# Window attention of a fused block: exponentials two steps ahead of the products, heads turned in pairs, and a share of the scaling and gating on GpSimd

**Profiler page.** One profiled execution on the slowest core, in us unless ns is written; L12 is line 12 of the kernel. 1 busy time (PEld: TensorE's weight loads), 2 busy tenths in 40 slices (PEclk: granted clock), 3 DMA queues, 4 the chain that ended last, 5 costly groups with the idle time before them and its releaser, 6 DMA issues.

```text
span 2627.4 us, 36853 instructions
## 1 busy us (share of the span) xinstructions
PE 2456.8 (94%) x11506; PEld 1896.9 (72%) x11506; DVE 2214.8 (84%) x2538; ACT 1863.2 (71%) x2318; POOL 245.2 (9%) x427
## 2 busy tenths in 40 slices
PE   2999888889799999999999999999999999999987
PEld 1467755545477788888888888888887888877762
DVE  6634557836789999999999999999999999988966
ACT  2123434632278888889988988888888898888861
POOL 3000030000110000000000000000000000000006
PEclk8999989999799999999999999999999999999998
DMA  7613310031399792925973779101994666999978
GB/s 303 248 59 125 153 57 9 1 136 64 142 396 397 271 370 86 352 87 187 370 276 117 280 260 370 40 32 45 346 397 162 239 239 249 394 395 396 397 284 305
DMA packets 231200, 593.72 MB, mean 226 GB/s; under 512 B 12961, under 2 KB 14285, under 8 KB 227949
## 3 DMA queue, kind: packets, MB, share of 16 engines
q1 hardware_dynamic: 211568, 521.80, 52.9%
q0 software_dynamic: 19584, 71.31, 7.2%
HBM read 536.43 MB, written 56.64 MB: 226 GB/s over the span
## 4 chain that ended last, share of the span: by engine, by line
PE 59%; DMA 9%; DVE 6%; issue 5%; ACT 3%; SPq 2%; POOL 1%; DVEq 0%; ACTq 0%; POOLq 0%
PE PS L998 48%; DMA R<-in_b_gate_up_dram 8%; PE PS L962 4%; PE PS L689 4%; DVE Q L1773 2%; SPq L455 2%; POOL W L682 1%; PE PS L887 1%; ACT Q L1321 1%; PE PS L821 1%; ACT Q L1332 1%; PE PS L941 1%; DVE W L1648 1%; ACT W L1238 0%; ACT W L1259 0%
## 5 line engine op out<-in xcount | busy, mean ns | idle before, releaser
L998 PE MATMUL PS<-Q 128*128 128x512 f32 x4992 | 1202.5, 393 | 3.1 <-DVE Q L1773 1.2
L998 PEld LDWEIGHTS PS<-Q 128*128 128x128 f32 x4992 | 924.8, 188 | 195.6 <-issue 6.0
L1773 DVE TENSOR_TENSOR Q<-W,Q 128x1024 fp32r<-128x1024 f32 x832 | 978.4, 1220 | 42.4 <-ACT Q L1321 37.2
L1321 ACT ACTIVATE Q<-W 128x1024 fp32r<-128x1024 f32 x828 | 832.9, 1049 | 15.9 <-PE PS L998 13.9
L998 PE MATMUL PS<-more_ring,Q 128*128 128x512 f32 x2496 | 601.6, 390 | 10.3 <-DVE Q L1790 10.3
L998 PEld LDWEIGHTS PS<-more_ring,Q 128*128 128x128 f32 x2496 | 467.5, 188 | 112.4 <-DVE more_ring L1773 15.6
L1773 DVE TENSOR_TENSOR more_ring<-W,more_ring 128x1024 fp32r<-128x1024 f32 x416 | 498.3, 1220 | 2.8 <-ACT more_ring L1321 2.3
L1321 ACT ACTIVATE more_ring<-W 128x1024 fp32r<-128x1024 f32 x416 | 432.5, 1055 | 61.8 <-PE PS L998 59.3
L775 PE MATMUL PS<-Q 128*128 128x512 f32 (+1 forms) x768 | 165.3, 378 | 17.4 <-DVE Q L1498 9.7
L775 PEld LDWEIGHTS PS<-Q 128*128 128x128 f32 x768 | 137.9, 200 | 46.1 <-issue 15.1
L689 PE MATMUL PS<-ident,R 128*128 128x128 f32 x960 | 139.3, 281 | 31.0 <-DVE R L1802 10.5
(11 more groups left out here) (252 smaller groups left out, 1887.8 us busy)
## 6 DMA issues: line engine op xcount, KB each, us to landing
W<-in_w_gate_up_dram SPq DMA_DIRECT2D x256, 1024.0 KB, 14.0
W<-in_w_down_dram SPq DMA_DIRECT2D x64, 2048.0 KB, 14.5
R<-in_b_gate_up_dram SPq DMA_DIRECT2D x64, 512.0 KB, 13.2
expert_rows<-R POOLq DMA_DIRECT2D x52, 512.0 KB, 7.0
W<-in_w_ada_dram SPq DMA_DIRECT2D x24, 1024.0 KB, 7.5
expert_rows<-W SPq DMA_DIRECT2D x4, 4096.0 KB, 29.6
W<-in_w_in_dram SPq DMA_DIRECT2D x4, 2048.0 KB, 8.8
W<-in_x_dram SPq DMA_DIRECT2D x3, 2048.0 KB, 12.8
```

The costliest lines, as they stand in the source:

```text
L998: m = pe.matmul(PS[:, 2 * h + a, :], rows[:, k, :], piece[place(s)][:, a * 512:(a + 1) * 512], start=(h == 2 and k == 0 and step == 0), st ...
L1321: a.activation(hi[place(s)], raw[:, s % NS, :], ACT.Copy).then_inc(hi_done, 1 + skip)
L1773: v.tensor_tensor(lo[place(s)], raw[:, s % NS, :], hi[place(s)].bitcast(F32), ALU.subtract).then_inc(lo_done, 1 + skip)
```

**Old kernel.**

| what | value |
|---|---|
| device time, median of 3 runs | 2628.81 us |
| device time of the profiled execution | 2629.02 us |
| its span in the profile | 2627.4 us |
| TensorE matmuls busy | 2456.8 us, 94% |
| VectorE busy | 2214.8 us, 84% |
| ScalarE busy | 1863.2 us, 71% |
| GpSimd busy | 245.2 us, 9% |
| first key transposes to the first output-projection matmul | 412.9 to 553.35 us |
| granted TensorE clock, whole span | 0.976 |

**Reference program.**

```python
def window_attention(q, k, v, sink):          # 8 query heads, 2 key heads, 1024 rows, blocks of 128
...
    s = jnp.einsum('bnikgd,bnjkd->bnkgij', qb, kb).astype(jnp.float32) * (HD ** -0.5)
...
    valid = (jnp.abs(kpos - qpos) <= ATT_WINDOW) & (kpos >= 0) & (kpos < S)
    s = jnp.where(valid[None, :, None, None], s, NEG_INF)
...
    p = jax.nn.softmax(jnp.concatenate([s, sink_logit], axis=-1), axis=-1)[..., :-1]
    o = jnp.einsum('bnkgij,bnjkd->bnikgd', p.astype(v.dtype), vb)
    return o.reshape(B, S, HQ, HD)

# in hybrid_mixer, on the output of the linear attention:
    o_gla = rms_norm(o_gla, g_gla_out) * jax.nn.silu(gg.reshape(B, S, GLA_HEADS, GLA_DV))
```

**Modification.** Exponentials of step `w + 2` (before: `w + 1`) are made while step `w` is multiplied, and scores run three steps ahead (before: two). There are four score buffers instead of three. The transposes of two heads go to PSUM banks 4 and 5 and one ScalarE copy takes both out; the products of a pair follow one pair later. Of the four divisions of a step VectorE keeps two, GpSimd does the other two. GpSimd also applies the GLA factor and the gate, 512 columns each. The negated maximum comes straight from one instruction with a negated copy of the sink values, in place of two. Semaphore names and the constants' count are adapted.

```diff
@@ -98,7 +98,7 @@
         kT = R[:, 0:1024]
         qT = R[:, 1024:2048].rearrange("p (b n) -> p b n", b=2)
 
-        SCB = [W[:, o:o + 1536].rearrange("p (j n) -> p j n", j=4) for o in (4096, 5632, 14336)]
+        SCB = [b.rearrange("p (j n) -> p j n", j=4) for b in (W[:, 4096:5632], W[:, 5632:7168], W[:, 14336:15872], late[:, 0:1536])]
 
         xn2 = R[:, 8192:10240].rearrange("p (b d) -> p b d", b=2)
         h2T = R[:, 10240:11264].rearrange("p (k s) -> p k s", k=KD)
...
@@ -165,7 +165,7 @@
         KS = W[:, 4096:4608].rearrange("p (b a n) -> p b a n", b=2, a=2)
         ST = W[:, 4608:5632].rearrange("p (b h a n) -> p b h a n", b=2, h=2, a=2)
         S = W[:, 5632:6656].rearrange("p (b q a n) -> p b q a n", b=2, q=2, a=2)
-        am = sb("am", [P, 3, 6, 4])
+        am = sb("am", [P, 4, 6, 4])
         OH = route[:, 2048:3072].rearrange("p (t k e) -> p t k e", t=NT, k=TOPK)
         MK = route[:, 3072:3328].rearrange("p (t e) -> p t e", t=NT)
         LG = route[:, 3328:3584].rearrange("p (t e) -> p t e", t=NT)
...
@@ -201,7 +201,7 @@
         CEI = sb("CEI", [1, 2 * NE], I32)
         IX = sb("IX", [P, 1], I32)
         bdn = R[0:NE, 10240:11264]
-        PTv = [W[:, 7168:7552], W[:, 7552:7936]]
+        PTv = [late[:, 1536 + 768 * b:2304 + 768 * b].rearrange("p (r n) -> p r n", r=2) for b in range(2)]
         SQ = sb("SQ", [P, D], mybir.dt.bfloat16)
         XS = W[:, 4096:5120]
         osq = R[:, 2048:2560].rearrange("p (h n) -> p h n", h=HEADS)
...
@@ -600,10 +600,36 @@
                 queries_decayed(1, p)
             for h in range(6, QH + KVH):
                 rotary(h)
-            pl.nop().then_inc(rot_ready, 1)
-            for t in range(NT):
+            pl.nop().then_inc(pool_const, 1)
+
+            def normalised(w):
+
+                nn = (min(NT, w // 2 + 2) - max(0, w // 2 - 1)) * P
+                pl.wait_ge(at_d, w + 1)
+                for j in HEAD_ORDER[2:4]:
+                    sc = SCB[w % 4][:, j, 0:nn]
+                    pl.tensor_scalar(sc, sc, am[:, w % 4, 5, j:j + 1], None, ALU.mult).then_inc(at_n, 1)
+
+            def gla_scaled(t):
+                ss = st[:, 48 + 4 * (t % 2):52 + 4 * (t % 2)]
+                o = O[:, t, :].rearrange("p (h n) -> p h n", h=HEADS)
                 pl.wait_ge(og_ssq, t + 1)
-                rstd(st[:, 48:52], DV, og_rstd)
+                link(pl.tensor_scalar(ss, ss, 1.0 / DV, EPS, ALU.mult, ALU.add))
+                link(pl.tensor_tensor(ss, ss, mhalf[:, 0:HEADS], ALU.pow))
+                link(pl.tensor_tensor(o, o, ss.unsqueeze(2).broadcast_to([P, HEADS, DV]), ALU.mult))
+
+            def gla_gated(t):
+                pl.tensor_tensor(O[:, t, :], O[:, t, :], GG[:, t, :], ALU.mult).then_inc(og_ready, 1)
+
+            normalised(0)
+            for w in range(2 * NT):
+                if w + 1 < 2 * NT:
+                    normalised(w + 1)
+                if w % 2:
+                    gla_scaled(w // 2)
+                elif w:
+                    gla_gated(w // 2 - 1)
+            gla_gated(NT - 1)
             pl.iota(cols, pattern=[[1, 256]], base=0, channel_multiplier=0, allow_small_or_imprecise_dtypes=True).then_inc(pool_const, 1)
             for t in range(NT):
                 pl.wait_ge(y_ssq, t + 1)
...
@@ -856,7 +882,7 @@
 
             def queries(t):
                 if t > 1:
-                    pe.wait_ge(at_pr, 8 * t - 9)
+                    pe.wait_ge(at_pr, 4 * t - 6)
 
                 for cc in range(4):
                     m = tr(PS[:, 4, cc * P:(cc + 1) * P], AQ[:, t, cc * P:(cc + 1) * P])
...
@@ -878,38 +904,47 @@
                 t, s = divmod(w, 2)
                 lo, hi = max(0, t - 1), min(NT, t + 2)
 
-                def with_v(n):
-                    q, g = 4 * w + n, n // 2
-                    pe.wait_ge(at_pr, q + 1)
-                    if w and n % 2 == 0:
-                        pe.wait_ge(at_or, 2 * w + g - 1)
+                def turned(g):
+                    q = 2 * w + g
+                    if q:
+                        pe.wait_ge(at_pr, q)
+                    for r in range(2):
+                        pe.wait_ge(at_v if g == 0 else at_n, 2 * w + r + 1)
+                        for b in range(hi - lo):
+                            m = tr(PS[:, 4 + r, b * P:(b + 1) * P], SCB[w % 4][:, HEAD_ORDER[2 * g + r], b * P:(b + 1) * P])
+                    m.then_inc(at_p, 1)
+
+                turned(0)
+                if w:
+                    with_v(2 * w - 1)
+                turned(1)
+                with_v(2 * w)
+
+            def with_v(q):
+
+                t, g = q // 4, q % 2
+                lo, hi = max(0, t - 1), min(NT, t + 2)
+                pe.wait_ge(at_pr, q + 1)
+                if q >= 2:
+                    pe.wait_ge(at_or, q - 1)
+                for r in range(2):
                     for b in range(hi - lo):
-                        m = pe.matmul(PS[64 * (n % 2):64 * (n % 2) + 64, 6 + g, 0:P], AKV[:, lo + b, P + g * HD:P + (g + 1) * HD],
-                                      PTv[q % 2][:, b * P:(b + 1) * P], start=(b == 0), stop=(b == hi - lo - 1))
-                    if n % 2:
-                        m.then_inc(at_o, 1)
-
-                pe.wait_ge(at_n, 4 * w + 4)
-                for n, j in enumerate(HEAD_ORDER):
-                    q = 4 * w + n
-                    if q >= 2:
-                        pe.wait_ge(at_pr, q - 1)
-                    for b in range(hi - lo):
-                        m = tr(PS[:, 4 + q % 2, b * P:(b + 1) * P], SCB[w % 3][:, j, b * P:(b + 1) * P])
-                    m.then_inc(at_p, 1)
-                    if n:
-                        with_v(n - 1)
-                with_v(3)
+                        m = pe.matmul(PS[64 * r:64 * r + 64, 6 + g, 0:P], AKV[:, lo + b, P + g * HD:P + (g + 1) * HD],
+                                      PTv[q % 2][:, r, b * P:(b + 1) * P], start=(b == 0), stop=(b == hi - lo - 1))
+                m.then_inc(at_o, 1)
 
             queries(0)
             scores(0)
             scores(1)
+            queries(1)
+            scores(2)
             for w in range(2 * NT):
-                if w + 2 < 2 * NT:
-                    if w % 2 == 0:
-                        queries(w // 2 + 1)
-                    scores(w + 2)
+                if w + 3 < 2 * NT:
+                    if w % 2:
+                        queries((w + 3) // 2)
+                    scores(w + 3)
                 products(w)
+            with_v(4 * NT - 1)
 
             for t in range(NT):
                 pe.wait_ge(og_ready, t + 1)
...
@@ -1234,10 +1269,10 @@
             def exponential(w, j):
                 a.wait_ge(at_m, w + 1)
                 if j < 4:
-                    sc = SCB[w % 3][:, j, 0:width(w)]
-                    a.activation(sc, sc, ACT.Exp, bias=am[:, w % 3, 1, j:j + 1], accum_out=am[:, w % 3, 2, j:j + 1]).then_inc(at_e, 1)
+                    sc = SCB[w % 4][:, j, 0:width(w)]
+                    a.activation(sc, sc, ACT.Exp, bias=am[:, w % 4, 1, j:j + 1], accum_out=am[:, w % 4, 2, j:j + 1]).then_inc(at_e, 1)
                 else:
-                    a.activation(am[:, w % 3, 4, :], am[:, w % 3, 3, :], ACT.Exp).then_inc(at_e, 1)
+                    a.activation(am[:, w % 4, 4, :], am[:, w % 4, 3, :], ACT.Exp).then_inc(at_e, 1)
 
             def outputs(w, g):
                 a.wait_ge(at_o, 2 * w + g + 1)
...
@@ -1247,23 +1282,22 @@
             queries(0)
             for j in range(5):
                 exponential(0, j)
+            queries(1)
+            for j in range(5):
+                exponential(1, j)
             for w in range(2 * NT):
-                if w % 2 == 0 and w + 2 < 2 * NT:
-                    queries(w // 2 + 1)
-                for r in range(4):
-                    q = 4 * w + r
+                if w % 2 and w + 3 < 2 * NT:
+                    queries((w + 3) // 2)
+                for g in range(2):
+                    q = 2 * w + g
                     a.wait_ge(at_p, q + 1)
-                    if q >= 2:
-
-                        a.wait_ge(at_o, q // 2)
-                    a.activation(PTv[q % 2][:, 0:width(w)], PS[:, 4 + q % 2, 0:width(w)], ACT.Copy).then_inc(at_pr, 1)
-                    if w + 1 < 2 * NT:
-                        exponential(w + 1, r)
-                    if r == 3:
-                        outputs(w, 0)
-                if w + 1 < 2 * NT:
-                    exponential(w + 1, 4)
-                outputs(w, 1)
+                    a.activation(PTv[q % 2][:, :, 0:width(w)], PS[:, 4:6, 0:width(w)], ACT.Copy).then_inc(at_pr, 1)
+                    if w + 2 < 2 * NT:
+                        for j in range(2 * g, 2 * g + 2 + g):
+                            exponential(w + 2, j)
+                    if q:
+                        outputs((q - 1) // 2, (q - 1) % 2)
+            outputs(2 * NT - 1, 1)
             for t in range(NT):
                 a.wait_ge(og_T, t + 1)
```

(74 more changed lines are left out.)

**Outcome.** Run time went down by 1.0%.

The changed kernel took 2599.84 us (median of 4 runs, 2598.06 to 2606.82) against 2628.36 us for the kernel before in the same rounds: ratio 0.9896, 95% interval 0.9876 to 0.9915.

What follows compares the result with a forecast made beforehand. TensorE and VectorE, almost full, wait on each other in a ring. About 12 us of waits and 4 at the end, less 3.5 at the start, plus 1 to 2 for semaphores, give about 14: 2615.0 us, range 2607 to 2624.

Steps and rivals of the forecast that it cites:

- That the launch moves by what the attention moves: Whole launch: the experts lie outside the change, so the launch time shifts only by what the attention shifts, about 14 us.
- What TensorE has to give, taken as the recorded waits: Attention stage, TensorE: waits for divisions (6.3 us) and most of those for copies (6.9 us) go, about 12 us.
- The wait for the queries' copy: Attention stage, TensorE: its 8.1 us wait for turned queries stays, since their copy now queues behind exponentials too.
- Exponentials two steps ahead as the part that removes the ring: Attention steps: exponentials leave the ring, so TensorE's 6.3 us of waits for divisions should go.
- the ring: Attention steps: TensorE and VectorE wait on each other through copy, exponentials of the next step, division and transposes.
- That VectorE no longer limits: Attention, two steps: VectorE loses divisions (1.6 us), gating (1.4) and small operations (0.3); about 11.2 of 16 us remain.
- GpSimd's price: Attention, two steps: a 384-column division costs at most 1 us; GpSimd needs about 8 of some 14 us, without limiting.
- Start and end: Attention's ends: a third masked maximum before the first products costs about 3.5 us; the last two steps save 4 us.
- The further 1 to 2 us: TensorE in the attention: fewer semaphore stops are worth a further 1 to 2 us.
- The way to the other side: GpSimd and VectorE slow each other, GpSimd's divisions cost 3 us or more; about 2636 us. Slower by over 0.2%: 0.08.

**Why the prediction was wrong.**

**The outcome and its main cause.** The launch fell by 28.5 us, from 2628.4 to 2599.8. The main cause is that heads are turned and copied in pairs and multiplied one pair later. That part, with exponentials one step ahead and all divisions on VectorE, took 2614.03 us where the kernel before took 2631.44 in the same rounds, and shortened the attention by 16.9 of 27.6 us (the shorter negated maximum and the fourth score buffer, which no run takes away, are in this number). The whole change without it took 2624.07 us, against 2630.97 before in its rounds. The delay by a pair is what makes the pairs pay: with each product directly behind its own pair, and all else as changed, the launch took 2626.75 us, against 2631.44 before, and TensorE stood 0.90 us at every pair. With single heads TensorE had one product of 0.81 us to fill the time in which ScalarE finished an exponential (0.70 us) and made the copy; a pair gives twelve products and puts one copy where two were. Two heads cost TensorE 2.84 us one by one and 1.88 us as a delayed pair. Of these 0.96 us, 0.38 come from another effect of the pair: its two runs of products go through different halves of the array and overlap. With both sent through one half a pair took 2.26 us and the attention 5.8 us longer.

**That the launch moves by what the attention moves.** Right: the attention, from the first masked maximum to the output projection, lost 27.6 us between the two traces, and the launch 28.5.

**What TensorE has to give, taken as the recorded waits: this step failed.** The forecast took TensorE as busy 14.03 of 16 us, let some 12 us of waits over the stage go, and left the busy time as it was. The waits were somewhat overrated: idle time before products, transposes and scores together fell by 9.5 us, from 26.1 to 16.6. The wait for the queries' copy stayed, as forecast, and grew from 8.1 to 10.8 us. But the busy time of the 352 products fell too, from 53.0 to 33.7 us. Of these 19.3 us, 12.3 are the overlap of two heads in the two halves of the array: with all products through one half they show 46.0 us. The other 7.0 come from longer runs: a matmul's record is longer than the distance to the next one (272 ns, 109 ns apart), so each break in a run leaves the end of a record standing alone, and busy time counts it. In the trace of before six products of one head last 0.87 us, in that of after twelve of two heads 1.15 us. TensorE now needs 12.5 us for two steps, waits included, where the forecast left it some 14. This is the larger part of what the forecast missed.

**Exponentials two steps ahead as the part that removes the ring: wrong in its weight.** With single heads depth brought nothing: stage 129.0 us with it, 128.2 without, and 15.70 us of TensorE for two steps in both. With pairs and all divisions on VectorE it brought 1.5 us of stage (118.2 to 116.7), and the launches don't differ beyond their intervals. Only with pairs and with GpSimd's share did it pay, 9.5 us (116.9 to 107.4). The forecast read the old ring off the waits for divisions, which were real, but behind them stood the hand-over of single heads at nearly the same period.

**That VectorE no longer limits: wrong.** It was forecast at 11.2 us for two steps. It is busy 12.1, its chain takes 12.71, and the chain of waits of the changed kernel lies on VectorE all through the steady part, with TensorE (12.5) close behind. The sum of its work was short, in part because GpSimd holds it up. In the kernel with pairs and depth but all divisions on VectorE two steps take 14.22 us, VectorE full; less four divisions (spaced 0.36 us) and the gate (0.61 and 0.69) that leaves 11.5 us, and 12.71 were measured. The difference, 1.2 us for two steps, is worked out and not isolated by a run of its own; its sign is seen in the records below.

**GpSimd's price.** A division of 384 columns was put at 1 us at most, and takes 1.34 us; GpSimd is busy 22.2 of 32 us. That it would not limit was right for the steady part. From 507.2 to 518.9 us it is the chain: its last divisions, factors and gate release the transposes of the GLA output. TensorE stood only 0.29 us for it there.

**Start and end.** A third masked maximum ahead of the first product was to cost 3.5 us; the first product now starts 13.9 us after the first maximum instead of 8.6, so the start cost 5.3. The end was to give 4 us; from the first product of the last two steps to the last product it took 10.4 us before (536.2 to 546.6) and 4.3 after (511.1 to 515.4), 6.1 less. The further 1 to 2 us that the forecast gave to fewer semaphore stops on TensorE were read from no measurement, and no run isolates them.

**The way to the other side,** GpSimd and VectorE in each other's way, is real and small: it takes some of the gain and never turned it.

**What to carry to other kernels.**

Where TensorE hands work to another engine and takes it back, count how much of its own work stands between the two, not how many waits the trace shows: the copy and whatever its engine does ahead of it must fit into that. Busy time of TensorE made of short runs is no floor; compare the spacing of starts in a long run of the same matmuls, and ask whether two runs can lie in different halves of the array. Measure a pace on the engine that finishes the work: an engine that runs ahead with buffers can keep its pace while the other falls behind. A change of three parts is best judged as a table of them on and off: here one part carried the gain, and another was worth nothing without it.

**What the runs showed of the hardware.**

**Two heads run side by side in the array.** Products whose outputs lie in partitions 0 to 63 and 64 to 127 overlap: in the trace of the changed kernel twelve of them take 1.08 us before TensorE goes on (503.48 to 504.56), in that of the kernel with both heads through one half 1.46 us (513.40 to 514.86). The Trainium skill, TensorEngine Tiling (Array Packing), section Key Properties, says that different tiles can execute weight loads and matmuls in parallel; the traces agree, by 0.38 us for a pair of six-product runs that stand one behind the other in the program.

**GpSimd can hold a small VectorE operation until it ends itself.** The changed kernel's instructions in order of time, 462 to 464 us:

```profile
462.70 1.04 POOL L619 TENSOR_TENSOR W<-W,st 128x512 f32<-128x512 f32 x1
...
463.24 0.52 DVE L1665 SCALAR_TENSOR_TENSOR am<-am,sinkb 128x4 f32<-128x4 f32 x1
```

The operation on four columns takes 0.52 us and ends with GpSimd's (463.76 and 463.74 us); beside a quiet GpSimd it takes 0.17 us. The Trainium skill, SBUF — State Buffer, section Who interferes with whom, has the port pair that the two engines share as an exclusive lock; this row agrees. VectorE's divisions show it less plainly. Groups between 450 and 482 us, first the kernel with pairs and depth and all divisions on VectorE:

```profile
L1670 DVE TENSOR_SCALAR W<-W,am 128x384 f32<-128x384 f32 x16 | 5.6, 417 | 0.1
```

then the changed kernel:

```profile
L611 POOL TENSOR_SCALAR W<-W,am 128x384 f32<-128x384 f32 x8 | 10.7, 1343 | 7.2 <-DVEq L1673 7.2
...
L1677 DVE TENSOR_SCALAR W<-W,am 128x384 f32<-128x384 f32 x8 | 4.1, 553 | 0.6 <-DVE am L1672 0.3
```

Beside GpSimd's divisions of 1343 ns the mean grows from 417 to 553 ns. In the four pairs between 458 and 480 us the first takes 0.42 us as before, and the second, 0.60 to 0.74 us, ends 0.45 to 0.46 us before GpSimd's. So none is held until GpSimd's ends; whether the second waits for an earlier point of it, the records leave open.

**TensorE's clock at the start of the stage.** In the changed kernel, with three masked maxima ahead of the first product, TensorE is busy 5.25 of the 8 us from 420, and from 428 it runs at the lower level of 1.2 GHz:

```profile
420.00:428.00 8.00, 5.25 (x20) 2.69 (x17) 6.77 (x16) 2.58 (x10) 2.24 (x3) 0.71 0.00 0
428.00:436.00 8.00, 7.31 (x34) 4.25 (x34) 7.69 (x17) 3.86 (x14) 4.64 (x5) 0.50 0.00 0
```

The granted clock (the last figure but two) was 0.50 to 0.79 in the second stretch in the five kernels with three maxima ahead, and 0.79 to 1.00 in the four with two. VectorE is the chain there as well (7.69 of 8 us), so little of it should have been lost; no run isolated it.
